# A conv as banded matmuls in eight phases for four, with the token norm applied ahead of the gates

**Profiler page.** One profiled execution on the slowest core, in us unless ns is written; L12 is line 12 of the kernel. 1 busy time (PEld: TensorE's weight loads), 2 busy tenths in 40 slices (PEclk: granted clock), 3 DMA queues, 4 the chain that ended last, 5 costly groups with the idle time before them and its releaser, 6 DMA issues.

```text
span 3412.6 us, 50495 instructions; the slowest of 8 cores (3369.4 to 3412.6 us)
## 1 busy us (share of the span) xinstructions
PE 3242.9 (95%) x15791; PEld 1553.4 (46%) x16080; DVE 1763.0 (52%) x3008; ACT 1428.4 (42%) x2741; POOL 661.8 (19%) x996
## 2 busy tenths in 40 slices
PE   6689999899998999999998999999999899999998
PEld 2444544444453444544444444444444444454443
DVE  5466424763366533674347743476435763267433
ACT  3265322663336521474324732266332653137421
POOL 2222103220032100330014200132003220033000
PEclk9899999999999999999999999999999999999999
DMA  8965964754555544454557244354455544435441
GB/s 155 188 143 90 159 117 78 162 106 80 112 168 122 83 80 75 107 110 75 104 120 200 53 89 80 84 113 100 75 111 148 143 87 75 79 101 109 78 75 62
DMA packets 147137, 366.35 MB, mean 107 GB/s; under 512 B 32960, under 2 KB 54720, under 8 KB 146880
## 3 DMA queue, kind: packets, MB, share of 16 engines
q0 software_dynamic: 66048, 227.58, 38.4%
q1 hardware_dynamic: 80288, 134.48, 13.5%
q10 hardware_dynamic: 544, 1.05, 0.1%
HBM read 530.81 MB, written 34.60 MB: 166 GB/s over the span
## 4 chain that ended last, share of the span: by engine, by line
PE 81%; DMA 7%; DVE 5%; issue 3%; POOL 2%; ACT 1%; SPq 1%; DVEq 0%; POOLq 0%; ACTq 0%
PE ps L363 45%; PE ps L619 26%; PE ps L525 6%; DMA arena<-wts 3%; DMA arena<-arena 2%; PE ps L562 1%; DVE arena L1000 1%; PE ps L421 1%; ACT arena L761 1%; PE ps L545 1%; DMA arena<-xT 1%; POOL arena L1373 1%; DVE arena L998 1%; DVE arena L1069 1%; DMA wvw<-arena 1%
## 5 line engine op out<-in xcount | busy, mean ns | idle before, releaser
L363 PE MATMUL ps<-arena 128*128 128x512 bf16 x8148 | 1831.6, 382 | 74.9 <-DMA arena<-wts 46.2
L363 PEld LDWEIGHTS ps<-arena 128*128 128x128 bf16 x8320 | 815.0, 98 | 1052.7 <-issue 101.0
L619 PE MATMUL ps<-arena 128*128 128x512 bf16 x4019 | 883.6, 379 | 4.2
L1194 DVE TENSOR_TENSOR arena<-arena 128x512 bf16<-128x512 f32 x512 | 354.4, 692 | 525.7 <-ACT arena L838 525.7
L619 PEld LDWEIGHTS ps<-arena 128*128 128x128 bf16 x4096 | 400.8, 98 | 483.3
L1311 POOL DMA_DIRECT2D arena<-wts x400 | 214.7, 544 | 1787.2 <-PE ps L363 914.4
L838 ACT ACTIVATE arena<-ps 128x512 f32<-128x512 f32 x512 | 305.5, 597 | 575.1 <-PE ps L363 568.9
L789 ACT ACTIVATE arena<-arena 128x512 bf16<-128x512 f32 x320 | 230.7, 721 | 435.0 <-DVE arena L1221 353.9
L678 ACT ACTIVATE arena<-arena 128x512 bf16<-128x512 f32 x392 | 238.7, 616 | 278.0 <-DVE arena L1221 269.0
L945 DVE TENSOR_TENSOR arena<-arena 128x512 f32<-128x512 f32 x392 | 268.6, 689 | 163.5 <-ACT arena L678 163.0
L1219 DVE TENSOR_TENSOR arena<-ps,arena 128x512 f32<-128x512 f32 x128 | 88.6, 692 | 462.7 <-PE ps L619 462.7
(11 more groups left out here) (93 smaller groups left out, 1905.3 us busy)
## 6 DMA issues: line engine op xcount, KB each, us to landing
arena<-wts POOLq DMA_DIRECT2D x400, 512.0 KB, 7.8
arena<-xT SPq DMA_DIRECT2D x54, 512.0 KB, 8.5
arena<-wbf SPq DMA_DIRECT2D x48, 576.0 KB, 5.0
arena<-waq SPq DMA_DIRECT2D x32, 512.0 KB, 15.7
arena<-wvw SPq DMA_DIRECT2D x32, 512.0 KB, 6.9
outT<-arena SPq DMA_DIRECT2D x32, 512.0 KB, 2.9
arena<-bands POOLq DMA_DIRECT2D x16, 576.0 KB, 9.9
wbf<-arena SPq DMA_DIRECT2D x16, 576.0 KB, 13.3
```

The source lines that it names most:

```text
L363: ins = e.matmul(ps, lhsT=w3[:, k, jj * 128:(jj + 1) * 128], rhs=rhs(k), start=(k == 0), stop=(k == 7))
L619: ins = e.matmul(ps, lhsT=wk(p, 128)[:, k % 16, :], rhs=part(hid, k, s), start=(k == 0), stop=(k == 31))
L1194: e.tensor_tensor(out=part(hid, cc * 4 + j, s), in0=t.full, in1=t.full, op=ALU.mult).then_inc(hidd.hit(*key), 1)
```

**Old kernel.**

- time, median of 3 runs: 3393.66 us (3388.4 to 3407.11)
- span of the profiled execution, slowest core: 3412.6 us
- TensorE busy: 3242.9 us (95%)
- VectorE, ScalarE, GpSimd busy: 1763.0, 1428.4, 661.8 us (52%, 42%, 19%)
- chain that ended last: TensorE 81%, DMA 7%, VectorE 5%
- conv matmuls (L421), 128 x 256: 1152, busy 129.1 us
- T matmuls (L545), 128 x 128: 512, busy 42.9 us
- all DMA: 366.35 MB, mean 107 GB/s

**Reference program.**

```python
u = rms_norm(x, norm_mix_g)
b_a, c_a, h_a, v_b, g_b = split(u @ w_in)                # five parts of 512 channels
y_a = b_a * causal_dwconv3(c_a * h_a)
glu = v_b * sigmoid(g_b)
cb = causal_dwconv31(glu) + conv_b_bias
y_b = silu(layer_norm(cb))                               # over the 512 channels
x = x + concat(y_a, y_b) @ w_out
x = x + cross_attention(rms_norm(x), rms_norm(mem))      # 4 heads, 256 memory tokens
x = x + w_down(relu(w_up rms_norm(x))**2)
# after both layers a final rms_norm
```

**Change tried.** PH becomes 8: 32 groups of 16 channels x 8 phases, 5 banded matmuls of 128 columns each, 4 groups to a PSUM bank. The bands are built on the chip from a table of taps and a mask and stored in DRAM, where float32 bands were loaded before. The two layout moves go through DRAM scratch. The input of the projections is multiplied by the RMS factor first (`normed`), and the scales behind them go. TensorE now runs gates, taps(0), conv, taps(1) with the layer norm sum in it, gate_b, output projection. The centring moves to GpSimd, with the layer norm gain of the upper half; `down` interleaves the two halves in another order. The output projection of the first half of the tokens runs one group after the other where six were open at once.

```diff
-PH = 4
+PH = 8
@@ load order of one pass
-        for jp in range(2):
-            seq += [("f", w + c + jp) for c in (C_G, C_V, C_C, C_H)]
-        seq += [("c", l * 8 + i) if n < nlayers else ("b", b + W_CONV + i) for i in range(8)]
+        seq += [("f", w + C_G), ("f", w + C_V), ("f", w + C_G + 1), ("f", w + C_V + 1), ("f", w + C_C), ("f", w + C_H)]
...
+        seq += [("b", b + W_CONV + i) for i in range(NCV)]
+        seq += [("f", w + C_C + 1), ("f", w + C_H + 1), ("f", w + C_B), ("f", w + C_B + 1)]
@@ TensorE
+            def norm_sum(n):
+                key = ("LN", n)
+                ps = bank(key, 7)
+                q.wait_ge(lad, n, NBK - 1, 0)
+                q.wait_ge(lad, n, NBK - 1, 1)
+                for i, src in enumerate((ln_sb, ln_qb)):
+                    for u in range(GB):
+                        ins = e.matmul(ps[:, i * CW:(i + 1) * CW], lhsT=bones.full, rhs=src.c(u), start=(u == 0), stop=(u == GB - 1))
...
                         in_group("C", n, sc, jj, s, 2 * jp + jj)
+                        if (jp, s, jj) == (1, 0, 1):
+                            norm_sum(n)
                         in_group("H", n, sh, jj, s, 2 * jp + jj)
...
             def conv(n):
+                ps_ = [take("b", l * NWB_L + W_CONV + i) for i in range(NCV)]
+                for g in range(NG):
+                    b, p = g // GB, ps_[g // GS]
...
+                    for m in range(NM):
+                        ins = e.matmul(ps[:, (g % GB) * CW:(g % GB + 1) * CW],
+                                       lhsT=slots[p % RING].full[:, (g % GS) * GROUP + m * 128:(g % GS) * GROUP + (m + 1) * 128],
+                                       rhs=glc.full[:, g0 + HM - m:g0 + HM - m + CW], start=(m == 0), stop=(m == NM - 1))
...
                 def y_ready(s, k):
                     if k < 4:
                         q.wait_ge(ya, "B", n, s, k)
                     else:
-                        for a in range(PH):
-                            for i in range(2):
-                                q.wait_ge(so[a][i][s], n)
+                        q.wait_ge(yld[k - 4], n)
...
-                pss = [bank(("O", n, 0, m)) for m in range(6)]
-                for kh in range(2):
-                    for m in range(6):
...
-                        for k in range(4 * kh, 4 * kh + 4):
-                            y_ready(0, k)
-                            ins = e.matmul(pss[m], lhsT=w3[:, k, (m % 2) * 128:(m % 2 + 1) * 128], rhs=phased(ycat, k, 0),
-                                           start=(k == 0), stop=(k == 7))
...
+                for m in range(6):
+                    out(0, m)
@@ TensorE, order of a pass
-                gates(n, 1)
-                taps(n, 1)
                 conv(n)
+                taps(n, 1)
                 gate_b(n)
@@ VectorE
+            def normed(n, s, k, src):
+                q.wait_ge(rr, "R", n, "mix", s)
+                e.scalar_tensor_tensor(out=part(xg, k, s), in0=src, scalar=vcol(n % nlayers * NV_L + V_MIX + k), in1=RA[s].full,
+                                       op0=ALU.mult, op1=ALU.mult).then_inc(xgm.hit(n, s, k), 1)
...
+            def scale(n, u):
+                blk = cb.r3(GB * u, GB * (u + 1))
+                q.wait_ge(lnr, n, 1)
+                q.wait_ge(lcp, n, u)
...
+                i_ = e.tensor_tensor(out=blk, in0=blk, in1=row(ln_v), op=ALU.mult)
+                if u >= 4:
...
+                    i_ = e.tensor_tensor(out=blk, in0=blk, in1=wide(n % nlayers * NV_L + V_LNB + GB * u), op=ALU.add)
@@ GpSimd
+            def centre(n, u):
+                blk = cb.r3(GB * u, GB * (u + 1))
+                q.wait_ge(lnm, n, 0)
+                e.tensor_tensor(out=blk, in0=blk, in1=row(ln_m), op=ALU.subtract).then_inc(lcp.hit(n, u), 1)
+                if u >= 4:
+                    q.wait_ge(lcp, n, u)
+                    e.tensor_tensor(out=blk, in0=blk, in1=wide(n % nlayers * NV_L + V_LNG + GB * u), op=ALU.mult).then_inc(lgp.hit(n, u), 1)
...
+                conv(n)
+                halo(n, 0, 2)
+                centre(n, 0)
+                halo(n, 0, 3)
+                centre(n, 1)
+                centre(n, 2)
+                halo(n, 1, 2)
+                centre(n, 3)
+                centre(n, 4)
+                halo(n, 1, 3)
+                for u in range(5, 8):
+                    centre(n, u)
@@ SyncE
+            def store_y(n, j):
+                q.wait_ge(ybd, n, 2 * j + 1)
+                e.dma_start(out=yscr[j].rearrange("q (c x) -> (q c) x", c=CH),
+                            in_=yb.full[:, 8 * j * CW:8 * (j + 1) * CW]).then_inc(yst[j].hit(n), 16)
+
+            def load_y(n, j):
+                q.wait_ge(yst[j], n)
+                e.dma_start(out=ycat.full[:, (4 + j) * TT:(5 + j) * TT].rearrange("p (q t) -> p q t", q=PH),
+                            in_=yscr[j].rearrange("q (p t) -> p q t", t=CW)).then_inc(yld[j].hit(n), 16)
```

More of the change, by code:

```diff
@@ L31 @@
 HM = NM - 1
-GC = 2
+GROUP = NM * 128
+TAPS = NM * PH
+GB = 4
+NBK = NG // GB
+GS = 3
+NCV = (NG + GS - 1) // GS
 RING = 10
-SLOT = GC * NM * 128
+SLOT = 2048
 C_G, C_V, C_C, C_H, C_B = 0, 2, 4, 6, 8
@@ L56 @@
 V_EPSQ = V_FINAL + 9
-NV = V_FINAL + 10
+V_MASK = V_FINAL + 10
+NV = V_MASK + CH
 class Buf:
@@ L228, in build_nc @@
         RA = [alloc(T, F32) for _ in range(NS)]
-        RB = [alloc(T, F32) for _ in range(NS)]
+        csq = [alloc(T, F32) for _ in range(2)]
         RC = [alloc(T, F32) for _ in range(NS)]
@@ L270, in build_nc @@
+        bst = [signal(f"bst{b}", 16) for b in range(NBK)]
         xa = [signal(f"xa{i}", 16) for i in range(8)]
@@ L351, in wait_xg @@
             def wait_xg(n, stage, s, k):
-                if n == 0 and stage == "O":
-                    q.wait_ge(xg0, s, k)
+                if stage == "O":
+                    q.wait_ge(xgm, n, s, k)
                 else:
@@ L378, in chan_next, with gates @@
                 q.wait_ge(ac, n - 1, "N", s, 7)
-                e.matmul(ps, lhsT=ones.full, rhs=RBb[s].full, start=True, stop=True).then_inc(full.hit(*key), 1)
-            def gates(n, jp):
+                e.matmul(ps, lhsT=ones.full, rhs=csqb[s].full, start=True, stop=True).then_inc(full.hit(*key), 1)
+            def gates(n):
                 l = n % nlayers
-                sg, sv = take("f", l * NW_L + C_G + jp), take("f", l * NW_L + C_V + jp)
-                for s in range(NS):
-                    for jj in range(2):
-                        in_group("G", n, sg, jj, s, 2 * jp + jj)
-                        if jp == 0 and jj == 0:
+                sg, sv = [0, 0], [0, 0]
+                for jp in range(2):
+                    sg[jp], sv[jp] = take("f", l * NW_L + C_G + jp), take("f", l * NW_L + C_V + jp)
+                if n == 0:
+                    chan_next(0, 0)
+                for s in range(NS):
+                    for jp in range(2):
+                        for jj in range(2):
+                            in_group("G", n, sg[jp], jj, s, 2 * jp + jj)
+                        in_group("V", n, sv[jp], 0, s, 2 * jp)
+                        if s == 0 and jp == 0:
@@ L443, in gate_b @@
-                free(ps_, ("B", n, 1, 3))
[L445 to L455, removed]
-                                           rhs=memn[l].c(k), start=(k == 0), stop=(k == 7))
-                    ins.then_inc(full.hit(*key), 1)
-                    free((p,), key)
@@ L460, in prod, with mem_proj @@
-            def prod(l, hd):
+                for s in range(NS):
+                    for j in range(4):
+                        in_group("B", n, ps_[j // 2], j % 2, s, j)
+                free(ps_, ("B", n, 1, 3))
+            def mem_proj(l, hd, which):
+                p = take("f", l * NW_L + (C_K, C_VP)[which] + hd)
+                key = ("K", l, hd, which)
+                ps = bank(key)
+                q.wait_ge(loaded(p), p)
+                w3 = wk(p, 256)
+                for eb in range(2):
+                    for k in range(8):
+                        q.wait_ge(mn, l, k)
+                        ins = e.matmul(ps[:, eb * 256:eb * 256 + 256], lhsT=w3[:, k, eb * 128:(eb + 1) * 128],
+                                       rhs=memn[l].c(k), start=(k == 0), stop=(k == 7))
+                ins.then_inc(full.hit(*key), 1)
+                free((p,), key)
@@ L488, in prod, with fold_keys, fold_values @@
                 free((p,), key)
-                take("s", (l, "A", hd))
                 take("s", (l, "W", hd))
-            def fold(l):
+            def fold_keys():
                 for hd in range(4):
-                    kv(l, hd)
+                    mem_proj(0, hd, 0)
                     if hd > 0:
-                        prod(l, hd - 1)
-                prod(l, 3)
+                        prod_a(0, hd - 1)
+                prod_a(0, 3)
+            def fold_values():
+                for hd in range(4):
+                    mem_proj(0, hd, 1)
+                    if hd > 0:
+                        prod_w(0, hd - 1)
+                prod_w(0, 3)
```

(184 more changed lines are left out.)

1061 lines of the change are left out of this document (506 added, 555 removed).

**Predicted.** TensorE, busy for 95% of the span, was taken to set the time. The conv's 56 us, less 19 for projection waits and 11 for loads, plus 10 at the start, gave 36 us gained: 3357 us, range 3312 to 3398 us.

**After the run.** Slower: a run takes 5.3% more time than it did.

| | before | after |
|---|---|---|
| time, median | 3407.11 us (5 runs) | 3585.32 us (5 runs) |
| ratio, 95% interval | | 1.0534 (1.0496 to 1.0571) |
| span of the profiled execution, slowest core | 3412.6 us | 3573.9 us |
| mean granted TensorE clock of that core | 0.982 | 0.957 |

The account below looks back on a forecast made before the run.

Parts of the forecast that it names:

- The conv falls from 15.94 to 8.9 us a pass: Conv stage on TensorE: 160 matmuls of 128 columns for 144 of 256, 7.0 us less in each of 8 phases, 56 us.
- The loads around the shorter conv cost 3 us a pass, 11 us more than before, and it is the second c and h weights that are late: Weight loads: eleven conv slots in ten ring places delay the second c and h half, 3 us where 1.62 us were waited.
- The projection waits 7 us a pass, because GpSimd's 12 operations of 1.28 us lead into two transfers: Output projection waiting for the conv half of its input: 7 us each phase, 2.3 us more than before, 19 us in all.
- the way in which the time was to end on the other side: Conv output's round trip through DRAM: with both transfers 8.71 us, projection waits 13 us a phase, 66 us more, about 3410 us.
- One group at a time leaves less to hide the round trip: Output projection: four matmuls, under 1 us, run before the conv half is needed, where 24 ran for 5.34 us.
- Normalising ahead is even with scaling behind, and the start gains 10 us: Gates and start: dropped deferred scales offset the wait for normalised input; smaller tap tables make the start 10 us better, a guess.

**Why the prediction was wrong.**

The kernel was forecast to gain 36 us and lost about 180. **The main cause is two waits of about equal size that the redesign brought.** The conv waits for its last bands in the passes that begin a tile, where they come behind the reload of x and beside the float32 weights: there it took 125.1 us in three passes for 47.8 (medians of the cores). And GpSimd's centring slows VectorE, which hands the output projection its inputs late: the rest of a pass up to the attention scores took 61.3 us more over seven passes, of which 44.2 go when three quarters of the centring are left out. Each was tested by leaving out work at its source. Without the reload the ratio falls from 1.0534 to 1.0364, 58 us; with a quarter of the centring left it is 1.0359, 60 us; with both edits it is 1.0206, 112 us back. The work left out is needed, so these runs show where the time goes, not how much of it can be had back.

- *The conv falls from 15.94 to 8.9 us a pass.* Right where nothing is waited for: 9.17 us. The four passes that begin no tile took 37.7 us together for 63.7 (medians of the cores).
- *The loads around the shorter conv cost 3 us a pass, 11 us more than before, and it is the second c and h weights that are late.* This step failed. The ring was looked at for the weights behind the conv, not for the conv's own bands. With eleven slots in a ring of ten the last three bands are requested only as the conv starts, and in passes that begin a tile 2 MB of x stand ahead of them in the same queue. One band landed 30.41 us after its issue, and TensorE of the slowest core waited 116.9 us for bands in all. Waits for the float32 weights stayed at 12.2 to 24.9 us on the eight cores, from 15.2 to 46.2. The Trainium skill, "DMA: Bandwidth & Descriptors", section "Queues, rings and completion order", says that descriptors of one ring are consumed in its order. The 30.41 us behind the reload, against a median of 6.3 us, fit that. The queue's order is not all of it: in that stretch the transfer engines were full, 64.2% of their time with the other queue, that of the float32 weights. With the reload moved behind the bands the conv of the tile starts fell to between 39.7 and 83.8 us on four cores, and where it fell most the rest up to the scores grew from 723.5 to 750.2 us; the time fell by only 27 to 44 us. Without the reload the tile starts still took 64.4 us (median), where three convs without a wait take 27.5. No run made the ring deeper or the weight loads fewer.
- *The projection waits 7 us a pass, because GpSimd's 12 operations of 1.28 us lead into two transfers.* The size came out near, 9.24 us in the pass looked at, but by luck, as the path was another: this step failed too. VectorE's scaling was put at no price, and VectorE was the path. It was busy for 21.54 of 24 us ahead of the projection, began its scalings up to 5.64 us after the centring they need had ended, and never stood idle for one. The operations of GpSimd were priced by a row in which VectorE left it alone. Side by side a centring had a median of 1.71 us, and VectorE's scaling 1.23 us where 0.68 is its shortest. With the centring cut to a quarter the scaling went back to 0.685 us, and from first scaling to last offset VectorE took 18.3 us for 24.9. The Trainium skill, "SBUF — State Buffer", section "Who interferes with whom", says that a VectorE instruction with two SBUF inputs contends with a GpSimd instruction that reads SBUF. The trace agrees: 1.75 us for two SBUF inputs beside a centring, 0.68 us for one from PSUM and one from SBUF. The transfers took 2.2 and 3.2 us (medians), so the way in which the time was to end on the other side, two of 8.71 us, did not occur; by the forecast's own terms it comes to about 3405 us and not to 3410. The wait before was also read from the slowest core, 32.1 us; the other seven waited 10.5 to 27.9 us.
- *One group at a time leaves less to hide the round trip.* Right in direction. In the four-phase kernel this part alone costs 1.06% (0.77 to 1.36), 36 us, and its wait grew from 4.69 to 9.84 us in the pass looked at. In the changed kernel six open groups give back only 0.55%, some 19 us (22.5 us of that stretch), for they then wait for VectorE's product with the gate, 56.0 us in all. It is not the main cause.
- *Normalising ahead is even with scaling behind, and the start gains 10 us.* Wrong in sign. The first pass takes 564.8 us for 543.9 (medians). About half of that, 10.8 us, is its conv, which waits for bands; 6.2 us lie ahead of the scores, where TensorE waits 23.0 and 19.0 us for sums and normalised input, and 4.9 us behind them.
- *Left out:* the late additions behind the token sum (26.4 us of waits, 1.0 to 5.5 before), and the granted clock. In both waits shown it falls to the lower level of 1.2 GHz: it was 0.50 from 1043 to 1069 us in a tile start, and the 40 conv matmuls that end there took 3.88 us where 80 took 4.66 us earlier in the same conv. Over the span of the slowest core it is 0.957 for 0.982. The stretch from the scores to down, where the token sum waits, is 24.2 us longer over seven passes; a shorter lag of the additions made the kernel slower (ratio 1.0710), as the waits went to the channel sums. The down stage is 16.7 us longer, all of it in the three passes ahead of a new tile, where TensorE waits three times 3.7 us for ScalarE between the two sums of the next tile's norm. With both main losses out 2.1%, some 70 us, remain over the kernel before. Their shares in the trace (scores to down, the bands that are still late, the down stage, the start) are read, not tested.

**What to carry to other kernels.**

When a stage gets shorter, count what must be loaded within it and when its slots come free: a ring of ten holds eight band slots ahead of the stage but not eleven, and bulk traffic ahead of the last piece turns a small lack into a wait of 27 us. Work moved to a less busy engine isn't free if both engines read SBUF: price it with both busy, and look at what the busier engine's next operation releases. A wait on TensorE costs more than its length where the clock falls with it, as here: 97 ns for a conv matmul behind the 27 us wait, 58 ns ahead of it.

**What the runs showed of the hardware.**

A VectorE operation on two float32 tiles in SBUF took up to 1.765 us beside GpSimd's centrings of 1.26 to 1.756 us, and 0.675 us alone. Which of the two pays is decided by which begins first. Of 64 scalings 40 began while a centring or gain ran on GpSimd: they took 1.154 to 1.765 us, and each ended 0.546 to 0.552 us after that operation. Seven began first and took 0.683 to 0.685 us, as good as alone. Of the centrings, 40 began while such a VectorE operation ran and took 1.705 to 1.756 us; 16 began first and took 1.260 to 1.272 us, and the first of each pass, beside none, 1.367 to 1.376 us. VectorE's product with one input from PSUM stayed between 0.677 and 0.686 us over all 64 of its occurrences.

Matmuls of 128 columns, each with its own weights, ran at 9.17 us for 160, 57 ns each, though one of their weight loads lasted 106 ns on average over the run: the loads overlapped, and TensorE had no gap at this width.
